# Two pairs of on-chip tiles change places in the expert units of a hybrid decoder step

**Profile.** The page is one execution under the profiler, slowest core; times in us unless marked ns, Lnnn a source line. Parts: engine busy times, 40 slices in busy tenths (PEclk is TensorE's granted clock), DMA queues, the critical chain, the costliest instruction groups (busy, mean ns, idle before and its releaser), DMA issues.

```text
span 1081.3 us, 16288 instructions
## 1 busy us (share of the span) xinstructions
PE 1064.6 (98%) x5883; PEld 922.7 (85%) x5883; DVE 887.0 (82%) x1303; ACT 681.8 (63%) x874; POOL 42.5 (4%) x56
## 2 busy tenths in 40 slices
PE   9999999999999999999999999999999999999997
PEld 8888999999999888788888888888888888878786
DVE  4898866566777888559989899899998999999876
ACT  2117544344454116458888888888888878888675
POOL 1000000000000000000010010100100000002100
PEclk9999999999999999999999999999999999999999
DMA  8442645545444433439999999999999999999921
GB/s 335 153 156 80 233 170 217 203 169 213 165 156 156 156 106 120 182 111 386 355 379 387 354 410 358 368 403 360 388 376 353 402 365 384 377 365 411 376 103 41
DMA packets 24340, 291.48 MB, mean 270 GB/s; under 512 B 3176, under 2 KB 3208, under 8 KB 7520
## 3 DMA queue, kind: packets, MB, share of 16 engines
q1 hardware_dynamic: 21184, 280.32, 67.8%
q0 software_dynamic: 3104, 10.46, 2.8%
HBM read 283.98 MB, written 6.79 MB: 269 GB/s over the span
## 4 chain that ended last, share of the span: by engine, by line
PE 92%; DVE 4%; ACT 2%; DMA 1%; issue 1%; POOL 0%; DVEq 0%; ACTq 0%; POOLq 0%
PE bank L694 16%; PE bank L698 16%; PE bank L697 15%; PE bank L745 13%; PE bank L772 8%; PE bank L769 8%; PE bank L773 8%; PE bank L785 2%; DMA ring<-wstream 1%; PE bank L628 1%; DVE cv L1543 1%; PE bank L593 1%; PE bank L612 1%; DVE wlo L1365 0%; PE bank L807 0%
## 5 line engine op out<-in xcount | busy, mean ns | idle before, releaser
L1365 DVE TENSOR_TENSOR wlo<-ring,whi 128x1024 fp32r<-128x1024 f32 x382 | 457.9, 1221 | 48.4 <-ACT whi L943 41.1
L943 ACT ACTIVATE whi<-ring 128x1024 fp32r<-128x1024 f32 x384 | 404.6, 1059 | 84.4 <-PE bank L694 71.7
L694 PE MATMUL bank<-whi,gh_hi 128*128 128x512 f32 x512 | 204.3, 399 | 0.1
L698 PE MATMUL bank<-whi,gh_lo 128*128 128x512 f32 x512 | 199.8, 390 | 0.0
L697 PE MATMUL bank<-wlo,gh_hi 128*128 128x512 f32 x512 | 199.5, 390 | 0.0
L769 PE MATMUL bank<-gh_hi,whi 128*128 128x264 f32 x480 | 138.0, 288 | 1.7 <-DVE gh_lo L1757 1.7
L772 PE MATMUL bank<-gh_lo,whi 128*128 128x264 f32 x480 | 136.0, 283 | 0.0
L773 PE MATMUL bank<-gh_hi,wlo 128*128 128x264 f32 x480 | 135.9, 283 | 0.0
L694 PEld LDWEIGHTS bank<-whi,gh_hi 128*128 128x128 f32 x512 | 96.2, 188 | 21.9 <-DVE wlo L1365 3.5
L698 PEld LDWEIGHTS bank<-whi,gh_lo 128*128 128x128 f32 x512 | 96.1, 188 | 20.9
L697 PEld LDWEIGHTS bank<-wlo,gh_hi 128*128 128x128 f32 x512 | 96.3, 188 | 18.3
(11 more groups left out here) (283 smaller groups left out, 1378.0 us busy)
## 6 DMA issues: line engine op xcount, KB each, us to landing
ring<-wstream SPq DMA_DIRECT2D x130, 2048.0 KB, 8.5
y_rows<-work POOLq DMA_DIRECT2D x7, 512.0 KB, 8.1
ring<-wstream SPq DMA_DIRECT2D x1, 1536.0 KB, 10.3
h<-x_in SPq DMA_DIRECT2D x2, 528.0 KB, 4.1
par<-par_in SPq DMA_DIRECT2D x2, 494.5 KB, 6.9
y_out<-work SPq DMA_DIRECT2D x2, 396.0 KB, 2.4
c_sample<-xc POOLq DMA_DIRECT2D x2, 372.0 KB, 3.6
stc<-state_in SPq DMA_DIRECT2D x2, 360.0 KB, 9.5
```

The lines of the kernel that those rows point to most:

```text
L694: mm = pe.matmul(out[:, :], xh, whi[:, pos, cols_], start=(k == 0), stop=False)
L698: mm = pe.matmul(out[:, :], xl, whi[:, pos, cols_], start=False, stop=(k == last))
L943: nc.scalar.activation(halves(whi[:, q % SPLITS, :]), unit_quarter(q), ACT.Copy).then_inc(S["hi"], 1)
L1365: v.tensor_tensor(halves(wlo[:, q % SPLITS, :]), unit_quarter(q), halves(whi[:, q % SPLITS, :].bitcast(F32)), ALU.subtract).then_inc(S["lo ...
```

**Old kernel.**

| | us |
|---|---|
| median of three runs | 1082.79 |
| the profiled execution's own time | 1083.09 |
| its span, from the first to the last instruction | 1081.3 |
| PE busy in the span | 1064.6 |
| DVE (VectorE) busy | 887.0 |
| ACT (ScalarE) busy | 681.8 |
| one unit, gate and up part and down part (the fourth unit) | 46.39 and 23.18 |

**Computes.**

```
def moe_swiglu(x, w_router, w_gate, w_up, w_down):
    logits = (x @ w_router).astype(jnp.float32)
    top_v, top_i = lax.top_k(logits, TOP_K)
    top_w = jax.nn.softmax(top_v, axis=-1)
    ...
    for e in range(N_EXPERTS):
        out = out + gates[..., e:e + 1] * swiglu(x, w_gate[e], w_up[e], w_down[e])
```

**Modification.** The two views exchange their memory: `xg` is laid over `hid`, and `hexp` over `gh`. Sizes fit either way (2048 of 2112 values in `gh`). No instruction, semaphore, wait, queue, bank or order is edited; the operand addresses of the instructions that name `xg` and `hexp` are all that differs.

```
         xg_hi, xg_lo = (g[:, :, :].rearrange("p c t -> p (c t)")[:, 0:KD * CAP].rearrange("p (c t) -> p c t", t=CAP)
-                        for g in (gh_hi, gh_lo))
+                        for g in (hid_hi, hid_lo))
         hexp_hi, hexp_lo = (g[:, :, :].rearrange("p c t -> p (c t)")[:, 0:KE * CAP].rearrange(
-            "p (c t) -> p c t", t=CAP) for g in (hid_hi, hid_lo))
+            "p (c t) -> p c t", t=CAP) for g in (gh_hi, gh_lo))
```

**Effect.** Run time stayed within half a per cent, up by 0.24%.

The changed kernel takes 1085.15 us (median of 18 runs, 1084.2 to 1087.73) against 1082.2 us before (18 runs, 1081.39 to 1084.5): a ratio of 1.0024, 95% interval 1.0018 to 1.003. That is slower by 2.6 us (1.9 to 3.2). The profiled execution took 1085.21 us, its span is 1083.4 us.

What follows compares the result with a forecast made beforehand. PE was taken as the bound, through the distance between matmul starts. +0.73 and -0.46 us gave +0.27 a unit, +2.2 over eight: 1085.3 for an execution like the profiled one, 1085.0 as forecast, range 1082.0 to 1086.2.

Steps and rivals of the forecast that it cites:

- The bound and the switch point: Units: PE's matmul step sets the time, and its length changes where PE's own operands change, not ScalarE's or VectorE's.
- the decay: Unit's start, back on gh: the long step dies away over the first steps, six taking 1.39 us.
- The tile and not the bank: Units: the 5.9 ns longer step goes with hid, so gate and up gets it and down loses it; chance 0.60.
- Rivals 1 and 4: Step belongs to the down part, or something else is the floor; address costs nothing, 1082.8 us; together 0.27.
- rival 2: Long step needs both hid as stationary tile and the down part's banks; both parts 226.7 ns, 1079.1 us; 0.06.
- rival 3: Either hid or the down part's banks suffices: gate and up slows, down does not recover; 1088.6 us; 0.07.
- The comparison within layer 0: Layer 0, same banks 0 to 3: 121.8 ns a matmul with hid against 120.9 with gh, 0.7% more; called support, no proof.
- +0.73 and -0.46 a unit: Gate and up part +0.73 us, down part -0.46 us, net +0.27 us a unit, +2.2 us over eight units.
- The chances (0.36 for slower by over 0.2%): Whole kernel: slower by over 0.2% (2.2 us) 0.36, within 0.56; the forecast lay right on that limit.
- The candidate for the cause: Layout: hid_lo alone of the four tiles begins at an odd multiple of 32 bytes, offered as cause of the longer step.
- Four such writes a unit would become 20 ns shorter: ScalarE's 128x512 split writes, 600 ns into hid and 580 into gh; two become 20 ns longer; counted as 0.

Runs made afterwards that it cites:

- g: Kernel before with 32 bytes ahead of gh_hi: gh_hi and gh_lo move 32 bytes against the weights, hid_hi brought back; 1087.15 us, one run (before 1083.19).
- f: Kernel before with 32 bytes ahead of whi: all six weight, gh and hid tiles move together, distances kept; 1083.41 us, one run (before 1083.19).
- experiment a: Kernel before with 32 bytes of padding ahead of hid_lo and 32 behind, putting hid_lo at a multiple of 64; ratio 0.9996 (0.9983 to 1.0008).
- e: Kernel before with 160 bytes ahead of hid_lo and 96 behind, so weights, gh and hid start alike modulo 256; 1079.97 us, ratio 0.9971.
- i: Layout of e, views as in the kernel before, gh_lo alone moved by 64 bytes modulo 256; 1086.28 us, one run (before 1081.31).
- j: Layout of e with wlo alone moved by 32 bytes modulo 256; 1091.34 us, one run (before 1081.31).
- b: Kernel before with 32 bytes ahead of gh_lo and 32 behind, hid_lo still at an odd multiple of 32; ratio 1.0076 (1.0059 to 1.0092).

**Why the prediction was right.**

**The bound and the switch point.** It rested on PE's step being what sets the time, and on the step changing at the row where PE's operand changes. Both held. At the edge the first six steps of the down part, now in gh, take 735.12 - 733.74 = 1.38 us (1.39 forecast), as the decay did at a unit's start:

```profile
733.74 0.40 PE L694 MATMUL bank<-whi,gh_hi 128*128 128x512 f32 x1
...
735.12 0.39 PE L694 MATMUL bank<-whi,gh_hi 128*128 128x512 f32 x1
```

**The tile and not the bank.** This was the choice with the least behind it (0.60 against 0.27), and the result settles it: with banks unchanged the steps exchange. Rivals 1 and 4 wanted both parts as before, rival 2 a short step in both, rival 3 a long one; none of them fits. The comparison within layer 0 was the row that pointed right.

**The sum.** Forecast +0.73 and -0.46 a unit, +0.27 net; the fourth unit shows +0.73 and -0.44, +0.29. The first unit, which was not worked out on its own, shows +0.92 and -0.46 (46.21 and 23.19 before), the eighth +0.79 and -0.89 (46.01 and 28.37 before). Seven such nets, taken from 477.05 to 966.10 against 476.91 to 963.72, are +2.24 us; the eighth gives 0.10 back. So eight units are +2.1 and the forecast had +2.2, but the agreement is in part luck: seven units gave 0.3 more than seven times +0.27, and the eighth, put at +0.27 like the others, gave -0.10. The first unit's +0.92 comes from a gate and up part that was shorter before (46.21) than the fourth's 46.39. The eighth's -0.89 isn't the step of hexp alone: in g, where hexp lies as before, that down part takes 27.39 us, and in f, with before's distances, 28.07. What sets it was not followed up. The span grew by 2.1 us, the timed median by more (2.6 by the ratio), which is within the scatter of single executions (1084.2 to 1087.73). The chances (0.36 for slower by over 0.2%) left more on the side of no change than on the one that came, since the forecast sat on that boundary.

**What was wrong in it.** Beside the sizes above, two things, neither of which entered the sum.
- The candidate for the cause, that hid_lo alone begins at an odd multiple of 32 bytes, failed in experiment a. It was the right tile and the wrong property; the distance modulo 256 is what e, f, g, i and j leave. The same tile lay at an odd multiple of 32 and 96 bytes off the others modulo 256, so it was named rightly for a wrong reason. The forecast didn't hang on the reason, as it took its step from the rows.
- "Four such writes a unit would become 20 ns shorter": they did not. The writes of line 968 take 600 ns in gh as they did in hid, and those of line 946 take 579 in hid. Their time goes with the line and not with the tile.

```profile
L968 ACT ACTIVATE gh_hi<-bank 128x512 fp32r<-128x512 f32 x4 | 2.4, 600 | 2.1 <-PE bank L628 2.1
...
L946 ACT ACTIVATE hid_hi<-bank 128x512 fp32r<-128x512 f32 x2 | 1.2, 579 | 0.0
```

**The pages.** The prediction set two pages of the Trainium skill against the trace: "SBUF — State Buffer", section "SBUF: two separate sides", and "TensorE: Matmul & The Clock Gate", section "Part 2: What happens when you issue a matmul", whose two independent read ports let a weight load take nothing from the running matmul. By that rule the exchange is free, and so is every padding here. The runs differ: g and f read the same tiles by the same instructions, with 32 bytes between stationary and moving tiles in g and none in f, and the gate and up part steps at 233.3 against 226.7 ns. The measurement decides. It doesn't show that the ports contend; it shows that the step depends on how the two operands' addresses lie to each other.

**Shown and not shown.** Shown for the units: the step is short when `whi`, `wlo` and both stationary tiles start alike modulo 256 (also 256 apart, as gh_lo lies to gh_hi), and long when one of them is 32, 64, 96 or 128 bytes off. g shows that a distance between the stationary pair and the moving pair is enough, with no distance within either. Shown for the dense stages: a distance within a pair costs 0.6 to 1.6 ns (before's hid, i, j), and moving the activations' pair as a whole costs nothing (g).

Open: what in the chip makes it so; distances under 32 bytes; why the excess doesn't grow evenly with the distance (6.6 ns for 32 in b, 4.1 for 64 in i, 5.9 for 96, 4.4 for 128); and whether in the units a distance within a pair costs something of its own, since there a tile off its partner is also off the other operand. The simplest picture, each weight load disturbed by the matmul that streams beside it, doesn't fit step by step. In a's down part the three steps of a group, from lines 698, 701 and 702 of that kernel, last 226.7, 232.7 and 234.0 ns on average over 18 groups. In the last of them whi streams while hid_hi is loaded, two tiles that start alike, and it is the longest. The mean over a group is therefore what the experiments explain, and not each step. Plain float32 matmuls were not varied on their own.

**What to carry to other kernels.**

Before calling a change of tiles neutral, compare the start-to-start step of the same matmul with each tile, over a stretch without transposes or waits: 6 ns in 227 don't show in a busy share, and they are 2.6% of every such step on a path that TensorE sets. For fp32r matmuls with 512 columns whose operands advance by multiples of 256 bytes, as here, lay the weights' tiles and the stationary tiles out so that all of them start at the same place modulo 256 bytes; here 256 bytes of padding were worth 3.1 us (1.5 to 4.7), about what the exchange cost. A tile whose size is not a multiple of 256 bytes passes its remainder on to the next one.

**What the runs showed of the hardware that was not expected.**

- The mean step of a weight load and a 128x512 fp32r matmul is 226.7 ns at a granted clock of 1.00 when stationary and moving tiles start alike modulo 256, and 231 to 233 ns when one of them is 32 to 128 bytes off.
- In the dense stage (128x264) a matmul takes 121.0 ns when the high and low moving tiles agree and 121.8 when they are 64 bytes apart; moving both by 32 bytes against the weights changes nothing there. With the weights' low tile 32 bytes off their high one it takes 121.6 (gh) and 122.6 (hid).
- The first step behind a group of transposes takes 0.31 to 0.32 us in either part. In the fourth unit, before and after, 6 to 9 further steps of up to 236 ns follow before the step is back at 226.7 where the tiles agree; where they don't, it stays at its long value.
